# Projecting three blocks before the shift is known: a reordered front stage of a hybrid attention and mLSTM layer on eight cores

## The chip, the cores and the metric

The kernel runs on the eight cores of one Trainium2 chip. Each core computes one sample of the batch with its own copy of all weights, and nothing passes between cores. The time is device microseconds of the slowest core. Profiles show one execution, of its slowest core unless another is named.

## The reference, cut to what matters

```python
shift, scale, gate = jnp.split((jax.nn.silu(c) @ w_ada + b_ada)[:, None, :], 3, axis=-1)
shift_c, scale_c, gate_c = jnp.split(jax.nn.silu(c_ctx) @ w_ada + b_ada, 3, axis=-1)
u  = (layer_norm(x)   * ln_in_g + ln_in_b) * (1 + scale)   + shift      # 2048 latent tokens
uc = (layer_norm(ctx) * ln_in_g + ln_in_b) * (1 + scale_c) + shift_c    # 256 context tokens
p  = u @ w_in                      # 2464 columns; 512 of them are x_m
xc = silu(dwconv3(x_m) + conv_b)   # then q, k, v, gates, the mLSTM scan and the attention
y  = concat(att * silu(z_a), hb * silu(z_m)) @ w_out
h_new = layer_norm(ALPHA * h + gate * y) * ln_g + ln_b
```

With A = ln_in_g (1 + scale) and B = ln_in_b (1 + scale) + shift, u is A times the normalised token plus B, channel by channel, so (A n + B) @ W = (A n) @ W + B @ W. The second term is one row of 512 numbers for the latent tokens and one for the context.

## The kernel before, in words

The program has three blocks one after the other, with a barrier of all engines between them: the front (to about 133 us), the mLSTM scan with the other projections (to about 330 us), and the attention with the output. The change is in the front alone.

The front takes 18 tiles of 128 tokens (two of context, sixteen latent). Six buffers `xt` hold them as they land; SP's queue brings tiles 0 to 5 at once and holds tiles 6 and on until the second half of `wxm`, the x_m columns of w_in, has landed. Tiles go in nine pairs `i`. DVE takes the statistics of a pair (`statistics`, L528 and L531), ACT or POOL makes the reciprocal deviation (`rstd`), DVE (pairs 0 to 4) or POOL (pairs 5 to 8) writes the normalised bf16 rows (`normalise`), TensorE transposes them (`transposes`, L325), ACT copies them into `uT` (`gather`, L461), and DVE multiplies by A and adds B in place (`modulate`, L546).

`modulate` and all behind it works by blocks `j`: block 0 is the context (256 columns), blocks 1 to 4 have 512 latent columns each. For a block TensorE multiplies `wxm` with `uT` (`project(j)`, L337, four groups f of eight matmuls), convolves over three taps (`conv(j)`, L353), makes the v rows (`tokens("v", j)`, L378), the gates (`gates(j)`, L366) and the k rows (`tokens("k", j)`, L381). ACT and DVE empty the results (L489 and L608 for x_m, L499 for the convolution, L469 and L614 for v, L477 and L627 for k). `conv(j)` needs x_m of block j + 1 too.

A and B come from 128 little matmuls (L412) on w_ada's columns 0 to 2047, which POOL's queue loads in four pieces ahead of `wxm`, all cast from f32 to bf16 on the way; the megabytes that a row of DMA issues shows are those written. The gate third of w_ada is loaded later in two pieces and used at the front's end (L441).

Two things set the order. Each engine works off its own list in program order, and a wait at the head of a list holds all that stands behind it. And all results of TensorE go through a ring of four PSUM banks, in the order of the list `groups`: group g waits until group g - 4 has been emptied by the engine that `free_at` names, ACT for even f and all of `conv`, DVE for odd f.

POOL also computes four residual tiles (L297, L301, L303), which SP stores (L228). The second block's SP queue begins with the loads of the rope tables into `extra`, for which DVE's L1096 waits.

Of the kernel before, what the change touches and what calls it, by code (L numbers as in the profile page):

```python
# [51 lines left out]
def build_nc():  # L52
# [81 lines left out]
    mhalf = sbx(sm2, "mhalf", [128, 2])  # L134
    wxm = rope2[:].bitcast(BF16).rearrange("p (k n) -> p k n", n=512)
# [9 lines left out]
    wadab = ycatT  # L145
# [46 lines left out]
    v_wbd, v_dcw = sem("v_wbd"), sem("v_dcw")  # L192
    t_ring, a_ring, v_ring = sem("t_ring"), sem("a_ring"), sem("v_ring")
# [5 lines left out]
    with nc.Block() as block:  # L199
        @block.sync  # L200
        def _(eng):
# [14 lines left out]
            for i in range(6, NT):  # L216
# [5 lines left out]
                if i == 17:  # L222
                    e.wait_ge(t_ring, gno["ada", 0, 0] + 1)
                    for t, r in ((gin, 0), (bin_, 1)):
                        eng.dma_start(out=t, in_=rows_d[r:r + 1, :].rearrange("o (a n) -> o a n", a=2).partition_broadcast(128)).then_inc(d_in, 16)
            for n, j in enumerate(FRONT_MADE):
                e.wait_ge(p_pre, n + 1)
                eng.dma_start(out=out_d[j * 128:j * 128 + 128, :], in_=xt[(j + 2) % 6]).then_inc(d_pre[n // 2], 16)  # L228

        @block.gpsimd  # L230
        def _(eng):
# [6 lines left out]
            for c in range(4):  # L238
                eng.dma_start(out=wadab[:, 2 * c:2 * c + 2, :], in_=wada_v[:, 2 * c:2 * c + 2, 0:2048]).then_inc(d_wada[c], 16)
# [1715 lines left out]
```

## Time and profile before

| | |
|---|---|
| median of the three runs shown | 650.86 us (631.53 to 696.14) |
| profiled execution, its time | 636.4 us |
| its span on the slowest core (core 6) | 634.9 us |
| spans of the eight cores | 623.6 to 634.9 us |
| TensorE matmul busy | 537.6 us (85%) |
| DVE, ACT, POOL busy | 437.0, 441.1, 298.4 us |

The page's strip of 40 slices (15.9 us each) shows where TensorE is not busy: in the first slices its digits are 0, 2, 4, 9, 4, 8, 9, 9, 8, while from slice 12 to slice 38 nearly all are 9. The time between a program's span and the time of its execution is 1.5 us here.

### The profile page before, as it was taken

The numbers are of one execution on the slowest core, as the hardware profiler recorded it, in microseconds if no ns is written. First come the engines' busy times: TensorE is split into PE (matmuls) and PEld (weight loads), VectorE is DVE, ScalarE is ACT, GpSimd is POOL, SyncE is SP. The second block draws the span as 40 slices with busy tenths as digits, with TensorE's granted clock in tenths as the row PEclk, the third lists the DMA queues.
The fourth block names the chain that finished last, engine by engine and source line by source line (L and its number), as shares of the span: only waits on it lengthen the run. The fifth ranks groups of instructions, "written<-read, shape, count | busy, mean of one in ns | idle before, by whom it ended". The sixth has DMA issues, their size and how long they took to land. (4 is left out here: it accounts for less than half of the span.)

```text
span 634.9 us, 16358 instructions; the slowest of 8 cores (623.6 to 634.9 us)
## 1 busy us (share of the span) xinstructions
PE 537.6 (85%) x5503; PEld 317.5 (50%) x5503; DVE 437.0 (69%) x1165; ACT 441.1 (69%) x641; POOL 298.4 (47%) x317
## 2 busy tenths in 40 slices
PE   0249489984886999999999899999999999999893
PEld 0235345562443555555555565555555555555551
DVE  1745864233787664778777875577878877788677
ACT  2031555542565764566679999999999999999862
POOL 5000266943343653131102357866776666666524
PEclk9967799978999999999999999999999999999997
DMA  8996387259200854000037633202233212112014
GB/s 168 201 162 206 137 183 123 99 63 43 42 1 2 137 34 67 2 1 2 2 76 151 126 68 107 68 2 69 100 102 101 68 58 79 66 38 68 34 35 165
DMA packets 40592, 51.68 MB, mean 81 GB/s; under 512 B 9952, under 2 KB 31456, under 8 KB 40384
## 3 DMA queue, kind: packets, MB, share of 16 engines
q1 hardware_dynamic: 24640, 36.51, 20.2%
q0 software_dynamic: 15872, 14.14, 17.0%
q8 instruction: 46, 0.75, 0.5%
q14 instruction: 34, 0.28, 0.2%
HBM read 50.90 MB, written 10.49 MB: 97 GB/s over the span
## 5 line engine op out<-in xcount | busy, mean ns | idle before, releaser
L1725 ACT ACTIVATE PT<-pair 128x1024 bf16<-128x1024 f32 x245 | 237.0, 1037 | 7.2 <-PE pair L1653 5.6
L1653 PE MATMUL pair<-Qh,Kn 128*128 128x512 bf16 x432 | 128.3, 378 | 4.1 <-DMA Kn<-Kn 2.0
L1669 PEld LDWEIGHTS pair<-VA,PT 128*128 128x128 bf16 x1960 | 87.4, 97 | 45.0 <-issue 0.5
L1669 PE MATMUL pair<-VA,PT 128*128 128x65 bf16 x1960 | 95.5, 193 | 0.0
L1677 PE MATMUL pair<-wout,ycatT 128*128 128x512 bf16 x256 | 71.0, 379 | 0.7 <-DVE uT L1783 0.7
L809 POOL TENSOR_TENSOR Vw<-Vtm,wt 128x516 bf16<-128x516 bf16 x36 | 38.1, 1062 | 68.4 <-PE pair L961 63.9
L1039 ACT ACTIVATE Cs<-Cst,Et 128x129 bf16<-128x129 f32 x128 | 41.0, 396 | 14.8 <-DVE Cst L1144 14.8
L337 PE MATMUL pair<-uT,rope 128*128 128x512 bf16 (+1 forms) x160 | 37.3, 400 | 11.4 <-DVE uT L546 11.2
L1725 ACT ACTIVATE wkv<-pair 128x1024 bf16<-128x1024 f32 x43 | 44.8, 1042 | 1.0 <-PE pair L1653 0.8
L1653 PE MATMUL pair<-Qh,Kh 128*128 128x512 bf16 x144 | 42.7, 378 | 2.3 <-PEq L783 1.1
L1653 PEld LDWEIGHTS pair<-Qh,Kn 128*128 128x128 bf16 x432 | 32.5, 97 | 23.2 <-issue 7.1
L1144 DVE SCALAR_TENSOR_TENSOR Cst<-Cst,Et,pair 128x129 f32<-128x129 f32 x136 | 38.0, 342 | 7.2 <-PE pair L951 7.2
L926 PE MATMUL pair<-uT,WBa 128*128 128x512 bf16 (+1 forms) x144 | 36.1, 400 | 5.5 <-ACT rope L1006 4.2
L822 POOL TENSOR_TENSOR wq<-rope 128x512 bf16<-128x512 f32 (+1 forms) x13 | 13.3, 1021 | 43.0 <-ACT rope L1006 38.4
L1526 POOL TENSOR_TENSOR ycatT<-uT 128x512 bf16<-128x512 f32 x16 | 18.9, 1181 | 29.2 <-DVE uT L1783 29.2
L267 POOL TENSOR_SCALAR stats<-stats 128x2 f32<-128x2 f32 x4 | 0.8, 192 | 67.3 <-DVE stats L531 67.2
L1774 DVE TENSOR_TENSOR Qh<-pair,rope 128x512 bf16<-128x512 f32 x30 | 20.6, 687 | 16.6 <-PE pair L1630 16.6
L337 PEld LDWEIGHTS pair<-uT,rope 128*128 128x128 bf16 x160 | 17.2, 110 | 29.3 <-issue 15.1
L912 PE MATMUL pair<-WBa,uT 128*128 128x512 bf16 x128 | 30.2, 379 | 0.5 <-ACT uT L1018 0.5
L489 ACT ACTIVATE xmT<-pair 128x512 bf16<-128x512 f32 (+1 forms) x10 | 5.6, 559 | 36.0 <-PE pair L337 36.0
L1135 DVE TENSOR_TENSOR S0m<-pair,tri_b 128x512 bf16<-128x512 f32 x32 | 22.0, 689 | 12.1 <-PE pair L945 11.6
L926 PE MATMUL pair<-uT,WBb 128*128 128x512 bf16 x128 | 30.2, 379 | 0.1
(268 smaller groups left out, 1182.6 us busy)
## 6 DMA issues: line engine op xcount, KB each, us to landing
ycatT<-w_ada POOLq DMA_DIRECT2D x6, 1024.0 KB, 22.0
extra<-x SPq DMA_DIRECT2D x6, 512.0 KB, 10.2
Kh<-x SPq DMA_DIRECT2D x6, 512.0 KB, 11.0
out<-uT SPq DMA_DIRECT2D x12, 256.0 KB, 2.6
uT<-x SPq DMA_DIRECT2D x10, 256.0 KB, 3.1
out<-xcT SPq DMA_DIRECT2D x10, 256.0 KB, 2.5
qnT<-x SPq DMA_DIRECT2D x4, 512.0 KB, 5.2
WBb<-w_in POOLq DMA_DIRECT2D x2, 1024.0 KB, 19.9
```

The source lines that it names most:

```text
L337: m = eng.matmul(bk[:, 0:N], lhsT=wxm[:, k, f * 128:(f + 1) * 128], rhs=uT[:, k, t0:t0 + N], start=(k == 0), stop=(k == 7))
L809: eng.tensor_tensor(out=Vw[n % 2][:, :, 0:129], in0=Vtm[:, ti, :, 0:129], in1=wt[:, dd, ti, :].unsqueeze(2).to_broadcast([128, 4, 129]), o ...
L912: m = eng.matmul(bk[:], lhsT=uT[:, k, t0 + f * 128:t0 + f * 128 + 128], rhs=W[:, k, :], start=(k == 0), stop=(k == 7))
L926: m = eng.matmul(bk[:, 0:N], lhsT=W[:, k, :], rhs=uT[:, k, t0:t0 + N], start=(k == 0), stop=(k == 7))
L1039: m = eng.activation(out=Cs[(n + 1) % 2][:, h, 0:129], in_=Cst[:, h, 0:129], func=AF.Copy, scale=Et[:, dd, ti, h:h + 1])
L1135: eng.tensor_tensor(out=S0m[n % 2][:], in0=bX.rearrange("p (h t) -> p h t", t=128), in1=tri_b[:, dd, :].unsqueeze(1).to_broadcast([128, 4, ...
L1144: m = eng.scalar_tensor_tensor(out=Cst[:, h, 0:129], in0=Cst[:, h, 0:129], scalar=Et[:, dd, ti, h:h + 1], in1=pupd[:, h, 0:129], op0=ALU.m ...
L1653: m = eng.matmul(SC[pair_no(g)][:, 512 * k:512 * k + 512], lhsT=KA[hp][a][:, kt * 128:kt * 128 + 128], rhs=Qh[a][:], start=True, stop=True)
L1669: m = eng.matmul(ACC[:, t, 0:65], lhsT=PT[slot_no(g)][:, k, 128 * t:128 * t + 128], rhs=VA[:, kt, 2 * hp + a, 0:65], start=(kt == 0 and t ...
L1677: m = eng.matmul(bk, lhsT=ycatT[:, k, j * 128:j * 128 + 128], rhs=wout[:, k, 512 * hf:512 * hf + 512], start=(k == 4 and j < 12), stop=(k ...
L1725: eng.activation(out=PT[slot_no(g)].rearrange("p k t -> p (k t)"), in_=SC[pair_no(g)][:], func=AF.Exp, scale=ATT_SCALE).then_inc(a_exp, 1)
L1774: m = eng.tensor_tensor(out=Qh[a][:], in0=bk, in1=rope2[:, qs], op=ALU.mult)
```

## The change

The front's work is put in another order, and the modulation is split:

- The four early loads of w_ada bring columns 1024 to 2047 (scale) alone. Columns 0 to 1023 (shift) come in two loads that POOL issues once tile 9 has landed (L285 of the new file).
- The little matmuls are split into two halves of 64 (`ada_half`): scale before `project(0)`, shift in the middle of `project(2)`.
- Blocks 0, 1 and 2 (`EARLY`) are modulated by A alone and projected without B. B @ W is formed by 32 little matmuls (group `bx`, L439), and DVE adds it to x_m (`shift_x`, 12 instructions, L610); `conv` waits for that by `v_fx`. DVE adds B to `uT` of those blocks later (`shift_u`, 24 instructions, L600).
- TensorE's order becomes: project 0, 1, transposes 3 and 4, project 2 with shift in it, `bx`, transposes 5 and 6, then conv and v of blocks 0 and 1, gates and k of block 0, project 3, and so on; transposes 7 and 8 come after conv 2 and after k of block 1.
- POOL's order: one of the four residuals is made between normalise 6 and normalise 7, the four small copies into `WBa` come last; the vectors `gin` and `bin_` are loaded two tiles earlier. The residuals no longer wait for the last modulation.

SP's hold of tile 6 until `wxm` has landed is in both kernels.

TensorE from `project(1)` on. Before (L337 project, L353 conv, L378 v, L325 transposes, L366 gates, L381 k rows):

```order
L337 MATMUL pair<-uT,rope 128x512 x32
L353 MATMUL pair<-xmT,dcw 128x256 x12
L378 MATMUL pair<-wbd_v,xmT 128x128 x8
L325 MATMUL pair<-ident_b,kvnT 128x128 x16
L366 MATMUL pair<-wgc,xcT 128x16 x4
L366 MATMUL pair<-wgc,xmT 128x16 x4
L366 MATMUL pair<-wgc,xcT 128x16 x4
L366 MATMUL pair<-wgc,xmT 128x16 x4
L381 MATMUL pair<-ident_b,xcT 128x128 x8
L325 MATMUL pair<-ident_b,wq 128x128 x16
L337 MATMUL pair<-uT,rope 128x512 x16
```

and now (L348 project, L336 transposes, L425 the shift half, L439 bx, L365 conv, L390 v):

```order
L348 MATMUL pair<-uT,rope 128x512 x32
L336 MATMUL pair<-ident_b,kvnT 128x128 x16
L336 MATMUL pair<-ident_b,wq 128x128 x16
L348 MATMUL pair<-uT,rope 128x512 x16
L425 MATMUL pair<-scc,ycatT 128x2 x64
L348 MATMUL pair<-uT,rope 128x512 x16
L439 MATMUL pair<-Bb,rope 128x2 x32
L336 MATMUL pair<-ident_b,kvnT 128x128 x16
L336 MATMUL pair<-ident_b,wq 128x128 x16
L365 MATMUL pair<-xmT,dcw 128x256 x12
L390 MATMUL pair<-wbd_v,xmT 128x128 x8
```

The context's conv, v, gates and k rows stood between the two projections; they now follow the second one, and two transposes are all that is left in between.

TensorE ahead of `project(4)`. Before, transposes 7 and 8 (L325) stand inside `project(3)`:

```order
L337 MATMUL pair<-uT,rope 128x512 x16
L325 MATMUL pair<-ident_b,kvnT 128x128 x16
L337 MATMUL pair<-uT,rope 128x512 x16
L325 MATMUL pair<-ident_b,wq 128x128 x16
L353 MATMUL pair<-xmT,dcw 128x512 x12
L378 MATMUL pair<-wbd_v,xmT 128x128 x16
```

and now transposes 8 (L336, the last row but three) stand next to `project(4)` (L348 x32), with the k rows of block 1 (L393) ahead of them:

```order
L378 MATMUL pair<-wgc,xcT 128x16 x4
L378 MATMUL pair<-wgc,xmT 128x16 x4
L393 MATMUL pair<-ident_b,xcT 128x128 x16
L336 MATMUL pair<-ident_b,wq 128x128 x16
L348 MATMUL pair<-uT,rope 128x512 x32
L365 MATMUL pair<-xmT,dcw 128x512 x12
L390 MATMUL pair<-wbd_v,xmT 128x128 x16
```

Conv, v, gates and k rows stood between the last transposes and the projection that needs them; now nothing does.

DVE between x_m of block 2 and x_m of block 3, before (L608 x_m, L528 and L531 statistics, L546 modulate, L614 v rows):

```order
L608 CAST xmT<-pair 128x512
L528 BN_STATS st_1<-extra 128x6 x4
L531 BN_AGGR stats<-st_1 128x2 x2
L608 CAST xmT<-pair 128x512
L528 BN_STATS st_0<-Kh 128x6 x4
L531 BN_AGGR stats<-st_0 128x2 x2
L546 TENSOR_SCALAR uT<-uT,AB 128x512 x8
L614 CAST Vtm<-pair 128x4x128 x2
L608 CAST xmT<-pair 128x512 x2
```

and now (L673 x_m, L714 and L610 the shift of x_m, L679 v rows, L591 modulate 3, L569 and L572 statistics 7, L692 k rows, L600 shift of uT):

```order
L673 CAST xmT<-pair 128x512
L714 COPY bxs<-pair 128x8
L610 TENSOR_SCALAR xmT<-xmT,bxs 128x256 x4
L610 TENSOR_SCALAR xmT<-xmT,bxs 128x512 x8
L679 CAST Vtm<-pair 128x4x128
L591 TENSOR_SCALAR uT<-uT,AB 128x512 x8
L569 BN_STATS st_1<-extra 128x6 x4
L572 BN_AGGR stats<-st_1 128x2 x2
L679 CAST Vtm<-pair 128x4x128 x2
L684 TENSOR_TENSOR gts<-pair,bgb 128x32
L692 COPY Ktm<-pair 128x512
L600 TENSOR_SCALAR uT<-uT,AB 128x256 x8
```

The two v rows of block 1 that DVE empties now stand behind modulate 3 and statistics 7.

The diff, cut:

```diff
+    EARLY = (0, 1, 2)
+    MADE_ORDER = (10, 12, 13, 11)
...
+    groups = [("w", 0, i) for i in range(3)] + [("wgc", 0, 0), ("wqk", 0, 0), ("scale", 0, 0)]
+    groups += all_of("x", 0) + all_of("x", 1) + [("x", 2, 0), ("x", 2, 1), ("shift", 0, 0), ("x", 2, 2), ("x", 2, 3), ("bx", 0, 0)]
+    for kind, j in (("c", 0), ("v", 0), ("c", 1), ("v", 1), ("g", 0), ("k", 0), ("x", 3), ("c", 2), ("v", 2), ("g", 1), ("k", 1),
+                    ("x", 4), ("c", 3), ("v", 3), ("g", 2), ("k", 2), ("c", 4), ("v", 4), ("g", 3), ("k", 3), ("g", 4), ("k", 4)):
+        groups += all_of(kind, j)
...
-                eng.dma_start(out=wadab[:, 2 * c:2 * c + 2, :], in_=wada_v[:, 2 * c:2 * c + 2, 0:2048]).then_inc(d_wada[c], 16)
+                eng.dma_start(out=wadab[:, 2 * c:2 * c + 2, 1024:2048], in_=wada_v[:, 2 * c:2 * c + 2, 1024:2048]).then_inc(d_wada[c], 16)
...
+            e.wait_ge(d_xt[3], 32)
+            for c in range(2):
+                eng.dma_start(out=wadab[:, 4 * c:4 * c + 4, 0:1024], in_=wada_v[:, 4 * c:4 * c + 4, 0:1024]).then_inc(d_wada[6], 16)
...
-                    if f in (1, 3) and 2 <= j < 4:
-                        transposes(2 * j + 1 + f // 2)
+                    if (j, f) == (2, 1):
+                        ada_half("shift", 0, ((6, 32),) * 4)
...
+                e.wait_ge(v_fx, min(nxt, EARLY[-1]) + 1)
...
+            def shift_u(j):
+                jj = 1 if j == 0 else 0
+                t0, N = BLOCKS[j]
+                for c in range(8):
+                    m = eng.tensor_scalar(out=uT[:, c, t0:t0 + N], in0=uT[:, c, t0:t0 + N],
+                                          scalar1=AB[:, jj, 1, c:c + 1], scalar2=None, op0=ALU.add)
+                m.then_inc(v_fu, 1)
+
+            def shift_x(j):
...
+                for f in range(4):
+                    if f % 2 == 0:
+                        e.wait_ge(a_ring, free_at[gno["x", j, f]][1])
+                    m = eng.tensor_scalar(out=xmT[:, f, c0:c0 + N], in0=xmT[:, f, c0:c0 + N],
+                                          scalar1=bxs[:, f, jj:jj + 1], scalar2=None, op0=ALU.add)
+                m.then_inc(v_fx, 1)
```

## Rows read from the trace of the kernel before

**Rows 1.** Cores: span, mean granted share of TensorE's clock.
```profile
core 0: 625.9 us, clock 0.977
...
core 6: 634.9 us, clock 0.963
```

**Rows 2.** DMA, 0 to 50 us: total, POOL's queue, loads with us to landing.
```profile
DMA packets 4610, 8.54 MB, mean 171 GB/s; under 512 B 768, under 2 KB 2816, under 8 KB 4608
...
q0 software_dynamic: 3312, 5.29, 69.6%
...
ycatT<-w_ada POOLq DMA_DIRECT2D x4, 1024.0 KB, 29.1
```

**Rows 3.** Timeline of SP: start us, us, queue, line, transfer; the held tiles.
```profile
49.07 0.81 SPq L207 DMA_DIRECT2D qnT<-x  x2
```

**Rows 4.** DMA from 60 to 80 us, 40 slices: GB/s.
```profile
GB/s 393 434 434 344 82 25 8 0 0 0 0 0 0 0 0 0 0 74 57 279 393 410 426 410 418 401 434 426 393 82 8 0 0 0 0 0 33 0 123 0
```

**Rows 5.** DMA issues from 48 to 66 us: the held tiles 8 and 9.
```profile
extra<-x SPq DMA_DIRECT2D x2, 512.0 KB, 10.2
```

**Rows 6.** DMA issues from 96 to 114 us: the gate third of w_ada.
```profile
ycatT<-w_ada POOLq DMA_DIRECT2D x2, 1024.0 KB, 12.7
```

**Rows 7.** Timeline of PE: start us, us, line, work, count [idle before, what ended it].
```profile
35.73 1.05 PE L325 MATMUL pair<-ident_b,wq 128*128 128x128 bf16 x16 [1.83 <-ACT uT L461]
...
43.25 0.99 PE L412 MATMUL pair<-scc,ycatT 128*128 128x2 bf16 x32 [4.01 <-DMA ycatT<-w_ada]
49.00 13.40 PE L337 MATMUL pair<-uT,rope 128*128 128x256 bf16 x64 [4.75 <-DVE uT L546]
...
70.97 1.51 PE L325 MATMUL pair<-ident_b,wq 128*128 128x128 bf16 x16
77.23 6.03 PE L337 MATMUL pair<-uT,rope 128*128 128x512 bf16 x16 [4.74 <-DVE uT L546]
...
83.99 3.62 PE L337 MATMUL pair<-uT,rope 128*128 128x512 bf16 x16
...
94.62 3.61 PE L337 MATMUL pair<-uT,rope 128*128 128x512 bf16 x16 [1.69 <-DVE uT L546]
...
110.04 7.07 PE L337 MATMUL pair<-uT,rope 128*128 128x512 bf16 x32 [0.17 <-ACT Ktm L477]
...
131.60 1.74 PE L441 MATMUL pair<-scc,ycatT 128*128 128x2 bf16 x64 [0.39 <-ACT Ktm L477]
```

**Rows 8.** Timeline of DVE, the same columns.
```profile
21.46 1.29 DVE L528 BATCH_NORM_STATS2 st<-extra 128x6 f32<-128x512 f32 x2 [4.20 <-DMA extra<-x]
...
33.94 1.53 DVE L538 TENSOR_SCALAR wq<-Kh,stats 128x1024 bf16<-128x1024 f32 x2 [1.81 <-PE pair L325]
35.39 2.43 DVE L575 TENSOR_SCALAR dcw<-ident_f,vecs_sb 128x128 bf16<-128x128 f32 x12
...
59.66 2.46 DVE L528 BATCH_NORM_STATS2 st<-qnT 128x6 f32<-128x512 f32 x4
...
65.03 0.67 DVE L608 CAST xmT<-pair 128x512 bf16<-128x512 f32 x1
...
74.32 2.65 DVE L546 TENSOR_SCALAR uT<-uT,AB 128x512 bf16<-128x512 bf16 x8
```

**Rows 9.** Timeline of ACT, the same columns.
```profile
72.13 1.94 ACT L461 ACTIVATE uT<-pair 128x1024 bf16<-128x1024 bf16 x2 [0.56 <-PE pair L325]
```

**Rows 10.** One stretch: busy us (count) of PE, PEld, DVE, ACT, POOL; clock; DMA.
```profile
62.50:77.20 14.70, 6.22 (x76) 5.33 (x74) 12.88 (x29) 8.13 (x13) 2.15 (x4) 0.82 0.40 144
```

**Rows 11.** Timeline of DVE in the second block, core 6.
```profile
154.88 0.69 DVE L1096 TENSOR_TENSOR Kh<-pair,extra 32x512 f32<-32x512 f32 x1 [5.94 <-DMA extra<-rope]
```

**Rows 12.** Tile `out` from 110 to 150 us: landing of the four stores.
```profile
DMA to landing us min/median/max: 2.6/2.7/13.8
```

**Rows 13.** Timeline of PE on core 0, end of the front.
```profile
127.50 1.74 PE L441 MATMUL pair<-scc,ycatT 128*128 128x2 bf16 x64 [0.38 <-ACT Ktm L477]
```

**Rows 14.** Timeline of DVE on core 0, second block.
```profile
147.19 0.69 DVE L1096 TENSOR_TENSOR Kh<-pair,extra 32x512 f32<-32x512 f32 x1 [2.36 <-PE pair L926]
```

More of the change, by code:

```diff
@@ L303, in _ @@
                 eng.tensor_tensor(out=x_of(j), in0=x_of(j), in1=bin_, op=ALU.add).then_inc(p_pre, 1)
+            normalise(5)
+            normalise(6)
+            e.wait_ge(d_in, 32)
+            for t in (gin, bin_):
+                eng.tensor_scalar(out=t, in0=t, scalar1=ALPHA, scalar2=1.0, op0=ALU.mult, op1=ALU.mult).then_inc(p_in, 1)
+            residual_of(0)
+            eng.dma_start(out=WBa[:, :, 0:416], in_=win_v[:, :, 0:416]).then_inc(d_wba, 16)
+            normalise(7)
+            normalise(8)
+            e.wait_ge(t_ring, gno["shift", 0, 0] + 1)
+            for i in range(2):
+                eng.dma_start(out=wadag[i], in_=wada_v[:, 4 * i:4 * i + 4, 2048:3072]).then_inc(d_wada[4 + i], 16)
+            for n in range(1, 4):
+                residual_of(n)
+            e.wait_ge(d_wba, 16)
+            for to, fr in SWAP:
+                eng.tensor_copy(out=WBa[:, :, 416 + to:424 + to], in_=WBa[:, :, C_KR + fr:C_KR + fr + 8]).then_inc(p_watt, 1)
         @block.tensor
@@ L415, in _ @@
+            ada_half("scale", 1024, ((0, 16), (1, 16), (2, 16), (3, 16)))
             project(0)
             project(1)
+            transposes(3)
+            transposes(4)
+            project(2)
+            bk = bank("bx", 0, 0)
+            e.wait_ge(v_AB, 5)
+            for f in range(4):
+                for k in range(8):
+                    m = eng.matmul(bk[:, 2 * f:2 * f + 2], lhsT=wxm[:, k, f * 128:(f + 1) * 128], rhs=Bb[:, k, :], start=(k == 0), stop=(k == 7))
+            m.then_inc(t_ring, 1)
@@ L417, in _ @@
+            transposes(5)
+            transposes(6)
             conv(0)
             tokens("v", 0)
-            transposes(3)
+            conv(1)
+            tokens("v", 1)
             gates(0)
             tokens("k", 0)
-            transposes(4)
-            for j in range(2, 5):
-                project(j)
-                conv(j - 1)
-                tokens("v", j - 1)
-                if j >= 3:
-                    gates(j - 2)
-                    tokens("k", j - 2)
+            project(3)
@@ L430, in _ @@
+            conv(2)
+            transposes(7)
+            tokens("v", 2)
+            gates(1)
+            tokens("k", 1)
+            transposes(8)
+            project(4)
+            conv(3)
+            tokens("v", 3)
+            gates(2)
+            tokens("k", 2)
             conv(4)
@@ L642, in _ @@
             statistics(6)
[L643 to L660 removed]
+            x_feature(2, 1)
@@ new lines, in _ @@
+            e.wait_ge(v_ring, v_at["bx", 0, 0])
+            for j in EARLY:
+                shift_x(j)
+            v_tokens(0)
+            modulate(3)
+            statistics(7)
+            v_tokens(1)
+            gate_rows(0)
+            k_tokens(0)
+            shift_u(0)
+            x_feature(3, 1)
+            statistics(8)
+            x_feature(3, 3)
+            v_tokens(2)
+            gate_rows(1)
+            k_tokens(1)
+            modulate(4)
+            shift_u(1)
+            x_feature(4, 1)
@@ new lines, in _ @@
+            shift_u(2)
+            x_feature(4, 3)
+            v_tokens(3)
+            gate_rows(2)
+            k_tokens(2)
+            v_tokens(4)
+            gate_rows(3)
+            k_tokens(3)
+            gate_rows(4)
+            k_tokens(4)
+            bk = done("gate", 0, 0)
+            eng.tensor_tensor(out=ada[:, 16:24, :], in0=bk[:, 0:16].rearrange("p (n b) -> p n b", b=2),
+                              in1=vecs[:, V_BADA + 16:V_BADA + 24].unsqueeze(2).to_broadcast([128, 8, 2]),
+                              op=ALU.add).then_inc(v_ring, 1)
```

181 lines of the change are left out of this document (84 added, 97 removed).

## The prediction, as put on record before the changed kernel ran

> **What bounds the kernel now.** I read the strip of slices first, then the timelines of the front, then the DMA answers. The strip says that the scan and the attention keep TensorE busy, so only the front has idle time to give. There the first projection starts at 49.00 us after a wait of 4.75 us for DVE's modulation, which itself came behind the last piece of w_ada at 43.25 us [rows 7]. The x_m weights landed only just before 49.07 us, when SP's held queue went on [rows 3]. In the first 50 us 8.54 MB moved at 171 GB/s, and POOL's queue, nearly all w_ada, took 69.6% of the DMA engines' time [rows 2]. So the front's beginning is bound by DMA. From 77.23 us on it is bound by TensorE: project 2 waits 4.74 us for DVE, project 3 waits 1.69 us, project 4 waits 0.17 us, and the last group ends at 133.34 us [rows 7]. The stretch from 62.5 to 77.2 us between projects 1 and 2 is a wait for DVE, ACT and transposes, but TensorE is busy for 6.22 us of it [rows 10]: some 3 are two transposes of the 1.51 us kind, the rest, 3.2, is conv, v, gates and k of the context (about 1 us more of that conv stands just ahead). That cover is what the change takes away.
>
> All sums below are made against the profiled execution, 636.4 us (span 634.9). It stands 14.5 us under the median shown (650.86) and 4.9 over the lowest run. Two per cent, about what a measurement can tell from no change, is 12.7 us.
>
> **Weights sooner.** Four loads of 1 MB become four of half that, so 2.1 MB leave the queue ahead of `wxm`; at 171 GB/s that is 12.3 us [rows 2], and `wxm` lands at 36.8 instead of 49.1. The bounds: nothing, if the time goes by loads and not by bytes; 12.3, if by bytes at the rate of that stretch. I take 12.3, since the gate third, two loads with just the new row length, took 12.7 us at the median against 29.1 for the early ones [rows 2, 6].
>
> The Trainium skill, page "DMA: Bandwidth & Descriptors", section "Anatomy of one DMA — SWDGE (gpsimd) path", fits such a load as a fixed 2 us and its bytes at 436 GB/s. By that the 2.1 MB would be worth 4.8 us, and by that the change would end later than my sum says (the fourth rival); the trace disagrees so far, as 8.54 MB took 50 us and not 20.
>
> **Project 0.** Tile 3 ended DVE's wait at 21.46 us [rows 8]. Tiles 2 and 3 shared the engines with w_ada over some 11.5 us; alone, 1 MB of x takes about 2.6 us (near 400 GB/s [rows 4]), so about 8.9 were w_ada's and half of that, 4.4, goes. DVE runs without a gap from there, so the third transposes end at 36.78 - 4.4 = 32.4. The scale half is there by 43.25 - 12.3 = 31.0, so its 64 matmuls (0.99 us per 32) end at 34.4. DVE meanwhile has its last normalise (33.94 + 1.53 - 4.4 = 31.1), two small evictions that now come first (about 1.2) and the twelve scalings (2.43), to 34.7. The sum of the halves and the first modulation took 4.76 us from the last little matmul (44.24) to 49.00; so project 0 starts at 39.5, **9.5 us sooner**, with `wxm` there. Projects 0 and 1 take 13.40 again, to 52.9: they come out of an idle stretch as before.
>
> **Project 2.** DVE now empties x_m of block 1 (0.67) before it starts on statistics 3 and 4, which take 59.66 to 65.03, 5.4 us: done at 59.1. Two normalises of 1.53 end at 62.1, transposes 4 take 1.51, their gather 1.94, modulate 2.65, and two hand-offs of 0.17: project 2 starts at 68.5, 8.7 sooner than 77.23 [rows 7 to 9]. TensorE has only two transposes in these 15.6 us.
>
> **Project 3.** Project 2 takes 6.03 + 3.62 (the first half is slow after the idle: the granted clock was 0.82 in that stretch, a mean of 1.2 and 2.4 GHz [rows 10]), the shift half 1.98, `bx` 0.99, to 81.1; transposes 5 and 6 take 1.05 each, to 83.2. Then two limits show. ACT has both gathers (1.94 each, to 86.1) ahead of the context's convolution, whose four results fill the ring, so v of block 0 waits for two of these and starts near 87. DVE has emptied its half of it near 88.4 (a result takes 0.67 at most), then has modulate 3 (2.65), statistics 7 (2.7) and only then the two v rows of block 1 (0.67 each), so the ring lets project 3 start at 95.1; before it was 94.62. **The lead is used up here**: 26.6 us against 17.4, of which 2.97 is added and 4.2 moved work, 1.7 of wait goes, and 3.7 comes from the order on DVE and ACT. An instruction of `shift_x` is no row; it lies between nothing and a modulation's 0.33 (2.65 / 8), the nearest form, which I take: 12 x 0.33 = 4 us, hidden by the transposes and the gathers. Without them its first four would cost 1.3. POOL now waits for tile 9 ahead of pair 5, and makes a residual ahead of pair 7; tile 9 lands near 48 and DVE's statistics of pairs 5 to 7 end near 65, 71 and 94, so neither holds TensorE.
>
> **Project 4.** From project 3 to project 4 passed 15.42 us. The same work stands there now, but transposes 8 are last, and project 4 needs their gather (1.94) and modulate 4 (2.65) with a hand-off, while TensorE has nothing: 95.1 + 15.4 + 4.8 = 115.3, against 110.04. Below nothing this wait can't go, as no row lets the three run side by side.
>
> **To the front's end.** 23.3 us from 110.04 to 133.34 stay, and the first sixteen matmuls after the idle pay what project 2 paid, 6.03 - 3.62 = 2.4: 141.0, **7.7 us later**. DVE's 24 `shift_u` (0.33 at most, 7.9 us) fit into its idle time there; if the front's end were bound by DVE, they would all count.
>
> **The second block.** On core 6 DVE waited 5.94 us for the rope tables, 21.5 us after the front's last matmul [rows 7, 11]; on core 0, whose span is 9 us shorter [rows 1], it reached the same line 17.9 us after [rows 13, 14]. The tables were queued behind the last residual's store, which took 13.8 us against a median of 2.7 [rows 12]. Three of the four residuals now start once pair 8 is normalised, and no longer follow the last modulation, so that the last store lands well ahead of the front's end: -3.6 us. The rest is unchanged.
>
> **Sum:** 636.4 + 7.7 - 3.6 = **640.5 us**, no change that can be told. Each step may be off by 1 to 2 us, so this case's own range is 636 to 645.
>
> **Rivals.**
> 1. The lead is kept: the ring and DVE's order cost nothing and project 4 doesn't wait. Project 2 to project 3 is then the old 17.4 less its wait of 1.69, plus shift and `bx` (2.97) and the context's 4.2: 22.9 us, to 91.4; project 4 at 106.8, the end at 130.1. 636.4 - 3.2 - 3.6 = 629.6. For it: many small waits in such a chain overlap. Against it: each of the two is a fixed order of lists.
> 2. Slower: the shift half lands late, and TensorE stops in project 2. The loads are issued when tile 9 lands, about 36.8 + 1 + 10.2 = 48 [rows 5]. Two loads like the gate's land by 64, and 69 if four tiles of x go between; they are wanted at 68.5 + 6.0 = 74.5. From there each microsecond counts, since conv waits for the shift. If they fare like the early ones, whose last landed 38 us after its issue, that is 86 and 11.5 more, 652.
> 3. It doesn't do what it says: half-length rows cost as much as whole ones, `wxm` still lands at 49 and all behind it is 9.5 later: 650.
> 4. The bytes taken out are worth only what x alone reaches (near 400 GB/s [rows 4]), 5 us: `wxm` at 44, project 0 at 44, 645. It would be so if the early stretch were slow by the start of its transfers and not by w_ada. That is the rate of the skill's page named above, too; the early stretch's 171 GB/s speaks against it.
>
> **Chances.** Forecast 0.54; rival 1 0.15, with 0.04 more for its being more than 2% faster (under 623.7, for which project 0 would have to win 5 us more as well); rival 2 0.12, of which 0.08 over 649.1; rival 3 0.06; rival 4 0.09. So faster 0.04, same 0.54 + 0.15 + 0.09 + 0.04 = 0.82, slower 0.14. The range reaches from just under rival 1, 627, to just past rivals 2 and 3, 655; a median of few runs may stand above the sum, as the one shown does.
>
> **What would show it.** Right: project 0 near 39.5, project 2 near 68.5, TensorE idle for 13 us between them but for two transposes, project 3 no sooner than 93, an idle of 4 to 5 us ahead of project 4 that modulate 4 ends, no wait for the rope tables on any core, and a front that ends 4 to 10 us later. Wrong: `wxm` landing after 42, little matmuls waiting in project 2, or project 3 starting by 91.

## The result, and the profile after

The changed kernel takes 652.21 us (median of 4 runs, 650.64 to 652.88). The ratio to the kernel before is **1.031, 95% interval 1.027 to 1.035**; every time and ratio from here on counts only the runs in which no die's cores were slowed (of the kernel before 631.5 and 632.8 us), so that the median of 650.86 shown ahead of the prediction is not its base. It is slower by 3%; forecast was 640.5 and "no change that can be told". The profiled execution took 650.64 us, its span is 648.7, and the cores lie together:

```profile
core: us from the first to the last instruction, mean granted TensorE clock
core 1: 648.7 us, clock 0.952
core 2: 645.0 us, clock 0.949
```

The front of core 1, TensorE's timeline (start, duration, engine, line, operation, tiles, count, and in brackets the idle time ahead of it with what ended it). It answers to [rows 7]; `project` is now L348, the transposes L336, the gate third's matmuls L472:

```profile
38.33 13.47 PE L348 MATMUL pair<-uT,rope 128*128 128x256 bf16 x64 [3.92 <-DVE uT L588]
59.71 1.86 PE L336 MATMUL pair<-ident_b,kvnT 128*128 128x128 bf16 x16 [7.91 <-DVE kvnT L579]
68.72 5.04 PE L348 MATMUL pair<-uT,rope 128*128 128x512 bf16 x16 [5.43 <-DVE uT L588]
75.19 3.61 PE L348 MATMUL pair<-uT,rope 128*128 128x512 bf16 x16
84.32 1.85 PE L365 MATMUL pair<-xmT,dcw 128*128 128x256 bf16 x12 [2.93 <-DVE xmT L610]
95.21 8.75 PE L348 MATMUL pair<-uT,rope 128*128 128x512 bf16 x32
111.51 1.06 PE L336 MATMUL pair<-ident_b,wq 128*128 128x128 bf16 x16
126.43 8.64 PE L348 MATMUL pair<-uT,rope 128*128 128x512 bf16 x32 [13.86 <-DVE uT L591]
149.56 1.74 PE L472 MATMUL pair<-scc,ycatT 128*128 128x2 bf16 x64 [0.39 <-ACT Ktm L508]
```

Read from the top, project 0 starts 10.7 us sooner than in [rows 7], project 3 already 0.6 us later, and project 4 16.4 us later. The largest wait of the front is new: 13.86 us ahead of project 4, for the eight instructions of modulation 4. DVE's timeline there (a group of eight took 2.65 us in [rows 8]; L600 is the first shift of uT), and then the answer for line L591 in that stretch, with the shortest, median and longest instruction in ns:

```profile
114.26 11.91 DVE L591 TENSOR_SCALAR uT<-uT,AB 128x512 bf16<-128x512 bf16 x8 [2.06 <-ACT uT L492]
126.09 4.26 DVE L600 TENSOR_SCALAR uT<-uT,AB 128x512 bf16<-128x512 bf16 x8
```

```profile
L591 DVE TENSOR_SCALAR uT<-uT,AB x8: 402/1416/2570, 114.3 to 123.6; 128x512 bf16<-128x512 bf16 x8
```

The shortest is as long as one was in the kernel before (407 ns at the median); most of the others wait. POOL's timeline of the same stretch, the residuals (L291, L294, L296), says for what:

```profile
113.48 2.34 POOL L296 TENSOR_TENSOR extra<-extra,ycatT 128x1024 f32<-128x1024 f32 x1
115.80 1.39 POOL L291 TENSOR_SCALAR extra<-extra,nm,stats 128x1024 f32<-128x1024 f32 x1
117.34 2.34 POOL L294 TENSOR_TENSOR extra<-extra,ycatT 128x1024 f32<-128x1024 f32 x1
119.82 2.34 POOL L296 TENSOR_TENSOR extra<-extra,ycatT 128x1024 f32<-128x1024 f32 x1
122.14 1.39 POOL L291 TENSOR_SCALAR qnT<-qnT,nm,stats 128x1024 f32<-128x1024 f32 x1
123.68 2.34 POOL L294 TENSOR_TENSOR qnT<-qnT,ycatT 128x1024 f32<-128x1024 f32 x1
```

Five of POOL's instructions start within DVE's 11.91 us, and DVE's eight come through between them. In the kernel before, the residuals' first `tensor_tensor` waited for modulation 4 (`e.wait_ge(v_uT, 5)`), so the two never met; the change dropped that wait.

### The profile page after: what moved, and what is told of

It is laid out like the page before. It is cut to its first block and busy times, and to the rows that moved or that the text cites. A ratio compares the mean times of both kernels' runs of the same rounds, so it can differ in the third digit from the quotient of the medians.

```text
span 648.7 us, 16489 instructions; the slowest of 8 cores (645.0 to 648.7 us)
## 1 busy us (share of the span) xinstructions
PE 542.9 (84%) x5535; PEld 320.3 (49%) x5535; DVE 461.1 (71%) x1207; ACT 441.5 (68%) x643; POOL 301.3 (46%) x319
## 5 line engine op out<-in xcount | busy, mean ns | idle before, releaser
L1740 PE MATMUL pair<-Qh,Kn 128*128 128x512 bf16 x432 | 128.3, 378 | 3.7 <-ACT PT L1812 1.5
L348 PE MATMUL pair<-uT,rope 128*128 128x512 bf16 (+1 forms) x160 | 39.5, 418 | 23.2 <-DVE uT L591 13.9
L1013 PE MATMUL pair<-uT,WBa 128*128 128x512 bf16 (+1 forms) x144 | 35.8, 397 | 5.1 <-ACT rope L1093 3.9
L348 PEld LDWEIGHTS pair<-uT,rope 128*128 128x128 bf16 x160 | 17.8, 113 | 43.2 <-issue 30.0
L1861 DVE TENSOR_TENSOR Qh<-pair,rope 128x512 bf16<-128x512 f32 x30 | 20.6, 686 | 16.4 <-PE pair L1717 16.4
L999 PE MATMUL pair<-WBb,uT 128*128 128x512 bf16 x128 | 31.7, 392 | 0.0
L1764 PEld LDWEIGHTS pair<-wout,ycatT 128*128 128x128 bf16 x256 | 21.6, 97 | 16.8 <-issue 1.1
```

Source lines behind the costliest of these rows:

```text
L348: m = eng.matmul(bk[:, 0:N], lhsT=wxm[:, k, f * 128:(f + 1) * 128], rhs=uT[:, k, t0:t0 + N], start=(k == 0), stop=(k == 7))
L999: m = eng.matmul(bk[:], lhsT=uT[:, k, t0 + f * 128:t0 + f * 128 + 128], rhs=W[:, k, :], start=(k == 0), stop=(k == 7))
L1013: m = eng.matmul(bk[:, 0:N], lhsT=W[:, k, :], rhs=uT[:, k, t0:t0 + N], start=(k == 0), stop=(k == 7))
L1740: m = eng.matmul(SC[pair_no(g)][:, 512 * k:512 * k + 512], lhsT=KA[hp][a][:, kt * 128:kt * 128 + 128], rhs=Qh[a][:], start=True, stop=True)
L1764: m = eng.matmul(bk, lhsT=ycatT[:, k, j * 128:j * 128 + 128], rhs=wout[:, k, 512 * hf:512 * hf + 512], start=(k == 4 and j < 12), stop=(k ...
L1861: m = eng.tensor_tensor(out=Qh[a][:], in0=bk, in1=rope2[:, qs], op=ALU.mult)
```

## The experiments

(The expectations call DVE VectorE, ACT ScalarE and POOL GpSimd.) **Theory A**: a bf16 instruction of DVE with one input, from SBUF to SBUF, and an instruction of POOL on SBUF don't run side by side; whichever comes second waits until the other has ended. **Theory B**: the gate third of w_ada, whose loads POOL issues at 108 us, slows DVE as it lands. A third question is where the lead of 10 us at project 0 goes, since the kernel is behind by project 3 already.

All ratios are to runs of the kernel before on the same chip, whose median there was 630.0 to 630.8 us. The last three columns are us of the profiled core: the starts of two projections and how long modulation 4 took. "The front's end" is the end of the gate third's matmuls.

| run | us | ratio (95%) | project 2 | project 4 | modulation 4 |
|---|---|---|---|---|---|
| the change | 652.2 | 1.031 (1.027 to 1.035) | 68.7 | 126.4 | 11.9 |
| e1_wait | 649.1 | 1.031 (1.028 to 1.034) | 68.8 | 119.8 | 2.7 |
| e2_before_nowait | 640.1 | 1.017 (1.014 to 1.019) | 75.5 | 115.7 | 10.7 |
| e3_gate_late | 651.8 | 1.035 (1.032 to 1.038) | 67.7 | 128.3 | 12.8 |
| e4_clear | 643.5 | 1.022 (1.020 to 1.025) | 68.0 | 116.8 | 2.7 |
| f5_split | 647.1 | 1.025 (1.022 to 1.028) | 67.9 | 121.9 | 8.4 |
| f1_clear_late_start | 652.9 | 1.035 (1.033 to 1.037) | 76.1 | 125.3 | 2.7 |
| f2_clear_t8 | 642.0 | 1.018 (1.015 to 1.020) | 68.5 | 115.8 | 2.7 |
| f8_clear_stats | 641.6 | 1.019 (1.016 to 1.022) | 63.6 | 118.2 | 2.7 |
| f4_two_blocks | 634.9 | 1.006 (1.004 to 1.008) | 76.2 | 111.6 | 5.2 |
| f7_two_tidy | 630.4 | 0.999 (0.998 to 1.001) | 75.1 | 108.5 | 2.7 |
| f6_two_order | 626.3 | 0.993 (0.992 to 0.995) | 70.6 | 102.8 | 2.7 |

**e1_wait.** The wait is put back, for the three residuals that the change had freed:

```diff
+            e.wait_ge(v_uT, 5)
             for n in range(1, 4):
                 residual_of(n)
```

> The changed kernel with one wait put back: GpSimd's residuals 1 to 3 start only when modulation 4 is done. Theory A (VectorE's bf16 SBUF-to-SBUF scalar instructions and GpSimd's instructions on SBUF don't run side by side; the one that comes second waits for the other's whole instruction): modulation 4 takes 2.7 us instead of 11.9 and TensorE's wait ahead of project 4 falls from 13.9 to about 4.7, but the three residuals then lie beside the shifts of uT, whose eight instructions take about 12 us instead of 4.3; the evictions of x_m 4 stand behind them on VectorE, so conv 3 waits instead and the front ends no sooner than now: 648 to 654. Theory B (the gate third of w_ada, landing in that stretch, slows VectorE): modulation 4 stays near 11.9, 650.

Measured: 649.05 us. DVE's and TensorE's timelines of this run on core 3, and POOL's first residual instruction (modulation 4 is L592, the shifts of uT L601, x_m's evictions L674, conv L366):

```profile
116.88 2.67 DVE L592 TENSOR_SCALAR uT<-uT,AB 128x512 bf16<-128x512 bf16 x8 [2.06 <-ACT uT L493]
119.47 2.19 DVE L601 TENSOR_SCALAR uT<-uT,AB 128x512 bf16<-128x512 bf16 x8
124.90 0.69 DVE L674 CAST xmT<-pair 128x512 bf16<-128x512 f32 x1 [3.24 <-PE pair L349]
125.51 9.14 DVE L601 TENSOR_SCALAR uT<-uT,AB 128x512 bf16<-128x512 bf16 x8
119.81 8.44 PE L349 MATMUL pair<-uT,rope 128*128 128x512 bf16 x32 [4.62 <-DVE uT L592]
135.40 1.44 PE L366 MATMUL pair<-xmT,dcw 128*128 128x512 bf16 x3 [5.21 <-DVE xmT L674]
119.73 2.99 POOL L291 TENSOR_SCALAR extra<-extra,nm,stats 128x1024 f32<-128x1024 f32 x1 [7.51 <-DVE uT L592]
```

Modulation 4 has its 2.67 us back and the wait ahead of project 4 is 4.62 us, the 4.8 of the forecast. The first shift was under way when POOL came, and here POOL was the one to wait: DVE's eight took 2.19 us, POOL's instruction 2.99 where it takes 1.19 alone in e4_clear, and it ended 1.06 us behind the shift's last. The second shift met POOL's instructions already running, took 9.14 us for its eight (about 12 were expected of the shifts), and the eviction behind it came late for conv 3. Most of the stall has moved, as A expected and B did not: on the eight cores the front ends at 145.2 to 150.9 us, in the changed kernel at 149.4 to 151.7. The eviction from PSUM at 124.90 took its usual 0.69 us beside a `tensor_tensor` of POOL, so it was not held.

**e2_before_nowait.** The kernel before, less that one wait:

```diff
-                e.wait_ge(v_uT, 5)
                 e.wait_ge(p_in, 2 * n + 3)
```

> The kernel before, with nothing but the residuals' wait for modulation 4 taken out. A: the first two residuals then run beside modulation 4, which takes about 12 us instead of 2.7, and project 4 starts near 117 instead of 110; 5 to 8 us slower than the kernel before's undisturbed runs. B: its gate third is issued near 97 and unmoved, so nothing changes at modulation 4 and the time stays within 2 us.

Measured: 640.11 us, 10 us slower than the kernel before, more than the 5 to 8 expected. On its core 7 (DVE, POOL and TensorE):

```profile
102.58 10.71 DVE L545 TENSOR_SCALAR uT<-uT,AB 128x512 bf16<-128x512 bf16 x8 [1.79 <-ACT uT L460]
103.08 2.35 POOL L302 TENSOR_TENSOR extra<-extra,ycatT 128x1024 f32<-128x1024 f32 x1
114.03 1.86 PE L380 MATMUL pair<-ident_b,xcT 128*128 128x128 bf16 x16 [7.66 <-DVE Vtm L613]
115.69 8.03 PE L336 MATMUL pair<-uT,rope 128*128 128x512 bf16 x32
```

and project 4 on core 7 of the kernel before:

```profile
105.57 7.07 PE L337 MATMUL pair<-uT,rope 128*128 128x512 bf16 x32 [0.17 <-ACT Ktm L477]
```

Nothing of the change is in this kernel but the missing wait, and modulation 4 takes 10.71 us. Here v of block 2 stands behind it on DVE, so TensorE stops ahead of k (7.66 us); project 4 starts at 115.69 where it started at 105.57. This is the clash by itself.

**e3_gate_late.** The gate third's loads are issued behind the residuals:

```diff
-            for i in range(2):
-                eng.dma_start(out=wadag[i], in_=wada_v[:, 4 * i:4 * i + 4, 2048:3072]).then_inc(d_wada[4 + i], 16)
             for n in range(1, 4):
                 residual_of(n)
+            for i in range(2):
+                eng.dma_start(out=wadag[i], in_=wada_v[:, 4 * i:4 * i + 4, 2048:3072]).then_inc(d_wada[4 + i], 16)
```

> The changed kernel with the two loads of w_ada's gate third issued behind the residuals instead of ahead of them. A: modulation 4 takes 11 to 12 us and project 4 waits 13 to 14 us as in the changed kernel; 650. B: modulation 4 takes 2.7 us, project 4 waits 4.7, 641.

Measured: 651.8 us. With the loads issued at 127.43 us, modulation 4 ran before them, and was as slow:

```profile
114.85 12.78 DVE L591 TENSOR_SCALAR uT<-uT,AB 128x512 bf16<-128x512 bf16 x8 [2.06 <-ACT uT L492]
127.43 1.59 POOL L311 DMA_DIRECT2D ycatT<-w_ada  x2
```

B falls.

**e4_clear.** The residuals keep clear of modulation 4 and of the shifts of uT behind it; tile 11's goes behind pair 7's normalise, where it still meets the first shift (6.28 us for its eight), and the first residual stays beside `shift_x` (6.54 us):

```diff
-    MADE_ORDER = (10, 12, 13, 11)
+    MADE_ORDER = (10, 11, 12, 13)
             normalise(7)
+            residual_of(1)
             normalise(8)
...
-            for n in range(1, 4):
-                residual_of(n)
             e.wait_ge(d_wba, 16)
             for to, fr in SWAP:
...
+            e.wait_ge(v_fu, 3)
+            for n in range(2, 4):
+                residual_of(n)
```

> The changed kernel with GpSimd's residuals kept clear of VectorE's scalar instructions: the one of x tile 11 is made right behind pair 7's normalise, where VectorE has statistics, and tiles 12 and 13 wait until all shifts of uT are done (the small copies for the rope half go ahead of them). A: modulation 4 takes 2.7 us, each shift of uT about 2.2 to 3.3, project 4 waits about 4.7 us and starts near 117, the front's last matmul ends near 142: 641, some 9 us faster than the changed kernel, about what was forecast for it. B: modulation 4 stays near 12, 650.

Measured: 643.47 us, 8.7 less than the changed kernel, and 8.3 less than e3_gate_late, which has the clash too and ran on the same chip. On its core 4:

```profile
113.45 2.67 DVE L593 TENSOR_SCALAR uT<-uT,AB 128x512 bf16<-128x512 bf16 x8 [2.06 <-ACT uT L494]
116.76 9.30 PE L350 MATMUL pair<-uT,rope 128*128 128x512 bf16 x31 [5.00 <-DVE uT L593]
140.55 1.74 PE L474 MATMUL pair<-scc,ycatT 128*128 128x2 bf16 x64 [0.39 <-ACT Ktm L510]
```

The front ends at 142.3 us, forecast was 141.0. With the clash at modulation 4 gone, each start on this core is within 2.2 us of the forecast; and the kernel is still 2.2% slower than the kernel before.

**f5_split.** Does POOL's instruction keep DVE out as a whole, or do the two share a bandwidth? Each `tensor_tensor` of the residuals is cut in two:

```diff
-                eng.tensor_tensor(out=x_of(j), in0=x_of(j), in1=gin, op=ALU.mult).then_inc(p_in, 1)
+                for a in range(2):
+                    m = eng.tensor_tensor(out=x_of(j)[:, a, :], in0=x_of(j)[:, a, :], in1=gin[:, a, :], op=ALU.mult)
+                m.then_inc(p_in, 1)
```

> The changed kernel with each tensor_tensor of GpSimd's residuals cut into two instructions of half the columns (same work in all). A1 (an instruction of GpSimd keeps VectorE's out until it ends, and then VectorE has its turn): the stalls get half as long, modulation 4 takes 6 to 8 us instead of 11.9 and project 4 waits 8 to 10 us; 645 to 648. A2 (the two share a bandwidth, and VectorE gets what is left): the length of an instruction doesn't count, modulation 4 stays at 11 to 12 us, 650.

Measured: 647.05 us, 8.44 us for modulation 4, 10.37 us of wait. The answer for DVE's line in that stretch (ns, as above), and POOL's timeline, core 4:

```profile
L595 DVE TENSOR_SCALAR uT<-uT,AB x8: 399/1346/1493, 112.8 to 119.9; 128x512 bf16<-128x512 bf16 x8
```

```profile
115.88 2.53 POOL L295 TENSOR_TENSOR extra<-extra,ycatT 128x512 f32<-128x512 f32 x2
```

The longest instruction of DVE went from 2570 to 1493 ns when POOL's instruction went from 2.34 us to half of 2.53, with no less work on POOL. So the length of one instruction counts, a little more than the 6 to 8 us expected in all, and A's form is the lock: out until the other has ended, then a turn. The Trainium skill, page "SBUF — State Buffer", section "Who interferes with whom", says just this: VectorE's scalar operations in their two-port modes and GpSimd's instructions share one pair of ports, which the first to issue holds for its whole instruction while the other "fully blocks". The traces agree, with about 405 ns alone and up to 2570 ns behind a 2.34 us instruction, and in e1_wait with POOL held by DVE.

**f1_clear_late_start.** What is the early start worth? e4_clear with whole rows of w_ada loaded first:

```diff
-                eng.dma_start(out=wadab[:, 2 * c:2 * c + 2, 1024:2048], in_=wada_v[:, 2 * c:2 * c + 2, 1024:2048]).then_inc(d_wada[c], 16)
+                eng.dma_start(out=wadab[:, 2 * c:2 * c + 2, :], in_=wada_v[:, 2 * c:2 * c + 2, 0:2048]).then_inc(d_wada[c], 16)
...
-            for c in range(2):
-                eng.dma_start(out=wadab[:, 4 * c:4 * c + 4, 0:1024], in_=wada_v[:, 4 * c:4 * c + 4, 0:1024]).then_inc(d_wada[6], 16)
```

> The kernel of the last run (residuals kept clear) with whole rows of w_ada loaded first again, so that the early start of project 0 is undone and all else of the change stays. Theory L (the lead is carried through to project 3, and every step behind project 0 waits for the one before): wxm lands near 49, project 0 starts 9 to 10 us later, project 2 and the front's end 8 to 10 us later; 651 to 654. Rival (the stretch between projects 1 and 3 is set by VectorE's statistics and the x tiles, not by project 0): project 2 starts at most 4 us later and the time is 643 to 647, so that the early start was worth little by itself.

Measured: 652.93 us, 9.5 more than e4_clear (8.7 if each is set against the kernel before on its own chip). Core 5:

```profile
46.74 12.44 PE L347 MATMUL pair<-uT,rope 128*128 128x256 bf16 x64 [3.92 <-DVE uT L587]
76.10 6.19 PE L347 MATMUL pair<-uT,rope 128*128 128x512 bf16 x16 [5.43 <-DVE uT L587]
102.55 7.07 PE L347 MATMUL pair<-uT,rope 128*128 128x512 bf16 x32
125.31 8.94 PE L347 MATMUL pair<-uT,rope 128*128 128x512 bf16 x32 [4.22 <-DVE uT L590]
```

Project 2 again starts 29.4 us behind project 0 (30.4 in the changed kernel), so the lead is carried through to project 2; the front ends 7 us later (150.0 us at the median of the cores, 142.8 in e4_clear). The early loads are worth 7 to 9.5 us; the other parts of the change cost some 22. These four starts also show where: set against [rows 7], f1 needs 1.1 us more from project 0 to 2, 9.1 more from 2 to 3 and 7.3 more from 3 to 4.

**f2_clear_t8 and f8_clear_stats.** Two of the forecast's steps on the order of lists, each mended in e4_clear by itself. f2, TensorE's list (ScalarE's `gather(8)` goes ahead of `k_tokens(1)`, and DVE's `modulate(4)` ahead of `gate_rows(1)`, in the same way):

```diff
+            transposes(8)
             gates(1)
             tokens("k", 1)
-            transposes(8)
```

f8, DVE's list:

```diff
-            x_feature(1, 3)
             statistics(3)
             statistics(4)
+            x_feature(1, 3)
```

> The kernel with the residuals kept clear, and the last transposes moved ahead of gates and k of block 1 on TensorE, their gather ahead of ScalarE's k, modulation 4 ahead of VectorE's gates and k. If the wait ahead of project 4 is the chain of these three, as forecast at 4.8 us, gates and k of block 1 (about 2.2 us of TensorE) now lie beside it: the wait falls to 2 to 3 us and the front ends about 2 us sooner, 641 to 642. If it is bound by VectorE or GpSimd otherwise, nothing changes: 643.5.

> The changed kernel with the residuals kept clear, and VectorE's statistics 3 and 4 moved ahead of its last eviction of x_m 1, as they stand in the kernel before. Forecast's step (the order on VectorE costs project 2 some 4 us): project 2 starts near 64 instead of 68. If what follows is a chain behind project 2, the front ends 3 to 4 us sooner too, 640; if the shift half's landing (55 to 62 us, one core later) and the convolution behind it bound the next stretch, the gain is gone by project 3, 643.5.

Measured: f2 642.04 us, 1.4 less than e4_clear, as expected; a wait of 3.17 us is left, now inside the k rows of block 1. f8 641.56 us, 1.9 less; by the times alone that can't be told from no change, as the intervals of the two ratios overlap. Core 4 of f8:

```profile
63.58 5.90 PE L350 MATMUL pair<-uT,rope 128*128 128x512 bf16 x15 [5.81 <-DVE uT L590]
71.87 1.84 PE L427 MATMUL pair<-scc,ycatT 128*128 128x2 bf16 x64 [2.39 <-DMA ycatT<-w_ada]
95.84 8.54 PE L350 MATMUL pair<-uT,rope 128*128 128x512 bf16 x31 [0.20 <-DVE gts L686]
```

Project 2 starts 4.5 us sooner, close to the 4 us that the forecast had put on this order. Then the shift half is not there, TensorE waits 2.39 us for it in project 2, all that waits for it is where it was, and project 3 starts at 95.84 (94.40 in e4_clear). That is the second case, but on this core alone: core 2 waits 0.91 us for the shift half, the other six not at all. On the seven cores other than core 4 the front of f8 ends at 138.6 to 140.9 us (139.4 on core 0, where project 2 starts at 61.8), in e4_clear at 140.4 to 144.5 on the eight (144.1 on core 0, 68.4). At the medians, 139.4 and 142.8, that is 3.4 us sooner, the first case. So this order does carry through to the front's end.

**f4_two_blocks, f7_two_tidy, f6_two_order.** Most of what the change costs must then lie between projects 2 and 4, into which the context's work was moved. These three keep the early loads and project only blocks 0 and 1 without the shift. f4 loads the shift half right behind `wxm` (tiles 10 and on wait for it), puts its product and `bx` behind project 1, and takes the lists of the kernel before from there, GpSimd's too; `shift_u` of the two blocks lies around project 3. TensorE's list:

```diff
-    EARLY = (0, 1, 2)
+    EARLY = (0, 1)
...
             project(1)
+            ada_half("shift", 0, ((6, 32),) * 4)
+            bk = bank("bx", 0, 0)
...
+            transposes(3)
+            conv(0)
+            tokens("v", 0)
+            transposes(4)
+            gates(0)
+            tokens("k", 0)
+            for j in range(2, 5):
+                project(j)
+                conv(j - 1)
+                tokens("v", j - 1)
```

> Half-length loads first as in the change, but only two blocks are projected without the shift: the shift half is loaded right behind the x_m weights (x tiles from 8 on wait for it), its product stands behind project 1, and from there TensorE, ScalarE and GpSimd follow the order of the kernel before (transposes inside projects 2 and 3, all residuals behind modulation 4). If the early start of 10 us is lost through the order behind project 1 and the clash of residuals with modulation 4, project 2 starts near 71 to 73 (77 before), project 4 near 105 to 107 and the front ends near 129 to 132: 626 to 632, as the kernel before or up to 1% faster. If the added products and shifts cost as much as the early start gives, the front ends at 134 or later and it is slower than before: 634 or more.

Measured: 634.88 us, at the edge of its second case. Core 6, DVE and POOL:

```profile
57.80 1.29 DVE L549 BATCH_NORM_STATS2 st<-extra 128x6 f32<-128x512 f32 x2 [1.25 <-DMA extra<-x]
104.01 5.15 DVE L571 TENSOR_SCALAR uT<-uT,AB 128x512 bf16<-128x512 bf16 x8 [1.21 <-ACT uT L481]
104.11 2.17 POOL L300 TENSOR_SCALAR ycatT<-ycatT 128x1024 f32<-128x1024 f32 x2
106.38 1.34 POOL L306 TENSOR_SCALAR extra<-extra,nm,stats 128x1024 f32<-128x1024 f32 x1
```

The first row says that tile 9 was there only at 57.8 us (POOL saw it at 44.6 in the changed kernel); the shift half is loading beside it now, and TensorE waits 7.13 us for that half behind project 1. So project 2 starts at 76.2 us where 71 to 73 were hoped for. And the clash is here too, in small: gamma and beta are scaled, and the first residual begun, beside modulation 4. f7 moves just that:

```diff
             normalise(6)
+            e.wait_ge(d_in, 32)
+            for t in (gin, bin_):
+                eng.tensor_scalar(out=t, in0=t, scalar1=ALPHA, scalar2=1.0, op0=ALU.mult, op1=ALU.mult).then_inc(p_in, 1)
             normalise(7)
...
+            e.wait_ge(v_uT, 5)
             for n, j in enumerate(FRONT_MADE):
...
-                e.wait_ge(v_uT, 5)
```

> The kernel with two blocks projected early, and only GpSimd's list changed: gamma and beta are scaled behind pair 6 instead of ahead of the residuals, and the residuals' wait for modulation 4 stands ahead of their first instruction instead of their second, so that nothing of theirs runs beside modulation 4. If GpSimd's instructions keep VectorE's out one by one: modulation 4 goes from 5.2 us to 2.7, and the front ends 2 to 3 us sooner: 632 to 633. If that wait isn't on the path that sets the end: no change, 635.

Measured: 630.35 us, 4.5 less than f4 where 2 to 3 were expected, and equal to the kernel before. f6 also moves pairs 3 and 4 into the stretch in which TensorE waits for the shift half. TensorE's list, and DVE's (ScalarE's `gather(4)` goes ahead of `c_features(0)` in the same way):

```diff
             project(1)
+            transposes(3)
             ada_half("shift", 0, ((6, 32),) * 4)
+            transposes(4)
             bk = bank("bx", 0, 0)
...
-            transposes(3)
             conv(0)
             tokens("v", 0)
-            transposes(4)
```

```diff
-            statistics(4)
-            x_feature(1, 3)
             normalise(3)
+            x_feature(1, 3)
+            statistics(4)
+            normalise(4)
             ada_sum("shift", 0, 3)
...
             shift_x(0)
-            normalise(4)
+            modulate(2)
             statistics(5)
             v_tokens(0)
```

> The same, and pair 3's and 4's transposes, gathers and normalisations taken into the stretch in which TensorE waits for the shift half (transposes 3 ahead of its product, 4 behind it, modulation 2 ahead of the context's v, statistics 5 behind it). If this stretch is bound by the order on VectorE: project 2 starts near 68 to 70 instead of 73 to 76, and the time is 626 to 630, the first that is not slower than the kernel before. If it is bound by the landing of x tiles 6 to 9 and of the shift half (48 to 58 us): project 2 comes at most 2 us sooner, 631 to 633.

Measured: 626.33 us, ratio 0.993 (0.992 to 0.995): faster than both kernels, though by less than the 2% named ahead of the prediction. Core 0, TensorE:

```profile
54.54 1.86 PE L334 MATMUL pair<-ident_b,kvnT 128*128 128x128 bf16 x16 [3.13 <-DVE kvnT L559]
56.82 1.84 PE L423 MATMUL pair<-scc,ycatT 128*128 128x2 bf16 x64 [0.41 <-DMA ycatT<-w_ada]
70.55 3.61 PE L346 MATMUL pair<-uT,rope 128*128 128x512 bf16 x16 [0.85 <-DVE gts L664]
102.80 7.07 PE L346 MATMUL pair<-uT,rope 128*128 128x512 bf16 x32 [0.17 <-ACT Ktm L497]
124.36 1.77 PE L461 MATMUL pair<-scc,ycatT 128*128 128x2 bf16 x64 [0.39 <-ACT Ktm L497]
```

Transposes 3 lie ahead of the shift half's landing, project 2 starts at 70.55, and from project 2 to project 4 pass 32.3 us, as in [rows 7] (32.8), where the changed kernel needs 57.7.

## Why the prediction was wrong, step by step

| step | forecast | changed kernel, core 1 |
|---|---|---|
| `wxm` landed (SP's held queue goes on) | 36.8 | 35.8 |
| project 0 | 39.5 | 38.3 |
| projects 0 and 1 | 13.40 | 13.47 |
| project 2 | 68.5 | 68.7 |
| project 3 | 95.1 | 95.2 |
| wait ahead of project 4 | 4.8 | **13.9** |
| project 4 | 115.3 | 126.4 |
| front's end | 141.0 | 151.3 |
| front's end to the last instruction | 498.0 | 497.4 |

- **Weights sooner, project 0: right.** The queue went on at 35.8 us where [rows 3] show 49.07. So the 2.1 MB were worth 13.3 us, close to the 12.3 taken at the rate of [rows 2]. By the Trainium skill, page "DMA: Bandwidth & Descriptors", section "Anatomy of one DMA — SWDGE (gpsimd) path", they would have been worth 4.8 us, an estimate from its 436 GB/s; the trace does not agree, and the measurement decides.
- **Project 2, project 3: their starts right to 0.2 us**, the lead used up at project 3 as forecast. One term in between was not: the twelve instructions of `shift_x` were to take 4 us and be hidden, but took 6.5 on core 1 (5.5 to 9.1 on the eight), and conv 0 waited 2.93 us for them. POOL's first residual lay beside them, and the longest of the twelve took 2.37 us: the clash was here already. Transposes 5 and 6 ended 1.8 us sooner than forecast (81.4, not 83.2), which made up for most of it, so that project 3's start is right partly by luck. f8_clear_stats shows that the order on DVE did cost project 2 its 4 us, and that mending it ends the front some 3 us sooner on most cores.
- **The wait ahead of project 4: this is the step that failed.** The sum took gather and modulation 4 at 1.94 and 2.65 us from the rows of the kernel before, where modulation 4 ran with POOL idle. The change dropped the residuals' wait for just that modulation. The prediction named it, in its part on the second block ("no longer follow the last modulation"), and costed it only as a gain for the last store. What runs beside modulation 4 once that wait is gone was not asked. e1_wait, e3_gate_late and f5_split show that it is the residuals, one instruction at a time; e2_before_nowait shows the same 10 us in the kernel before; e4_clear gives 8.7 us back to the changed kernel. The wait measured 13.9 us where 4.8 were forecast, 9.1 of the 11.1 us by which project 4 came late. Most of the other 2 are project 3's 32 matmuls: 8.75 us at a granted clock of 0.81, where those of project 4 took 7.07 in [rows 7]; the sum had put such a price on projects 2 and 4 alone.
- **The second block: right against core 6.** DVE reached the rope addition 19.3 us behind the front's end (170.61 us on core 1) and waited for TensorE alone; the rest of the span is 4.2 us shorter than on core 6 of the kernel before (3.6 forecast).
- **The base.** The profiled execution of the kernel before took 636.4 us; in the runs compared it took 628.4 to 633.6. The sum was made against the 636.4, so it stood 4 to 6 us high against the runs that decide the ratio. Core 6 alone made the base high: its front ended at 133.3 us, those of the other seven cores at 128.3 to 131.4, and from there to the end it took 501.6 us, the others 495.3 to 497.2. So the 3.6 us for the rope tables were a gain against that core and no other, and against the runs compared the 640.5 forecast was itself 1.3 to 1.7% slower. Without the clash at modulation 4 the kernel takes 643.5 us, within 3 of the forecast, and is 2.2% slower.

Where the early start went: it is worth 7 to 9.5 us (f1_clear_late_start). Projecting a third block early took conv, v, gates and k of the context out of TensorE's idle time behind project 1 and put them behind project 2, and it took transposes 5 to 8 out of projects 2 and 3, where their gathers and modulations had been hidden. With two early blocks and these put back the kernel is 8.6 us faster than e4_clear (f4_two_blocks), 13.1 with the clash in f4 gone (f7_two_tidy). f4 and f7 move several things at once, the loads of the shift half too, so the 13.1 us are not split between them; f2_clear_t8 and f8_clear_stats show 1 to 3 us each for two of the steps.

## What to carry to other kernels

When a change drops a wait, look up not only who is released, but what the released instructions will run beside; a duration taken from a trace holds only for the neighbours that it had there. DVE's SBUF-to-SBUF scalar instructions and POOL's long instructions should be given different stretches, or POOL's cut short. A step started early pays only if what had been hiding behind it is hidden again: the same early loads gave 3.1% more, no change and 0.7% less with three arrangements behind them (the change, f7 and f6).

## What the runs showed of the hardware that was not expected

- DVE's `tensor_scalar` (bf16, 128x512, SBUF to SBUF) takes 402 to 412 ns alone in e4_clear, and up to 2570 ns beside POOL's `tensor_tensor` (f32, 128x1024) in the changed kernel, which takes 2.34 us there as alone. Beside POOL's instructions of half that length, an instruction of DVE took at most 1493 ns.
- It goes the other way too: with DVE's eight already under way, POOL's `tensor_scalar` (f32, 128x1024, 1.19 us alone) took 2.99 us in e1_wait. So an instruction's time in a timeline can hold a wait for the other engine.
- Instructions of DVE that are not held beside POOL's `tensor_tensor`: a cast of 128x512 from PSUM (0.69 us) in e1_wait, and in e4_clear the statistics of a pair, 2.46 us as in [rows 8], beside residual 11's addition:

```profile
101.45 2.46 DVE L571 BATCH_NORM_STATS2 st<-Kh 128x6 f32<-128x512 f32 x4
100.99 2.35 POOL L296 TENSOR_TENSOR qnT<-qnT,ycatT 128x1024 f32<-128x1024 f32 x1
```
